# Both full norms: GpSimd adds the eight chunks of squares, TensorE sums one tile

## The diff under test

The squares of the eight chunks are added into the first chunk's tile by GpSimd, one chunk after the other, and TensorE sums that one tile (two matmuls) where it summed eight (sixteen). For the first norm GpSimd's adds stand between its multiplies that make `h2`, and the sums move from inside `finish` to behind `up(0)`. For the final norm, the last two chunks get a PSUM bank and a signal each (the norm's own bank moves from 2 to 4), and ScalarE applies the final scale of a chunk right after its square for the first six chunks, where it did all squares first.

```diff
@@ -228,8 +228,8 @@
         sem(n) for n in ("s_filled", "p_set", "sum_lat", "pv_done", "c_filled", "pc_set"))
     sums_filled, inv_set, oc_set, v_filled, cat_set = sem("sums_filled"), sem("inv_set"), sem("oc_set"), sem("v_filled"), sem("cat_set")
     x_new = [sem("x1_set"), sem("x2_set")]
-    n_sq, n_filled, n_eps, n_pow, n_diag, n_wide = (
-        [sem(f"{n}{i}") for i in (1, 2)] for n in ("n_sq", "n_filled", "n_eps", "n_pow", "n_diag", "n_wide"))
+    n_sq, n_add, n_filled, n_eps, n_pow, n_diag, n_wide = (
+        [sem(f"{n}{i}") for i in (1, 2)] for n in ("n_sq", "n_add", "n_filled", "n_eps", "n_pow", "n_diag", "n_wide"))
     relu_set, hid_set, y_set, stored = sem("relu_set"), sem("hid_set"), sem("y_set"), sem("stored")
 
 
@@ -241,9 +241,9 @@
     source = {"ada": lambda s, i: a["w_ada"][s, i], "gate": lambda i, d: a["w_gate"][i, d], "w_o": lambda k, _: a["w_o"][k], "w1": lambda f, _: a["w1"][f], "w2": lambda f, _: a["w2"][f]}
 
 
-    ACC = (((0, (0, 1)), (1, (2, 3)), (2, (4, 5)), (3, (6, 7))), ((0, (0, 1, 2)), (1, (3, 4, 5)), (3, (6, 7))))
+    ACC = (((0, (0, 1)), (1, (2, 3)), (2, (4, 5)), (3, (6, 7))), ((0, (0, 1, 2)), (1, (3, 4, 5)), (2, (6,)), (3, (7,))))
     HIDDEN = (4, 5, 6, 7)
-    NORM = (7, 2)
+    NORM = (7, 4)
     SUMS = (4, 7)
 
     def v_out(p):
@@ -458,13 +458,21 @@
             nc.gpsimd.tensor_copy(h2[:, :, N:NS], mod[:, SHIFT2, :, :]).then_inc(h2_shift, 1)
             nc.gpsimd.memset(r_row[:, N:NS], 1.0).then_inc(ones_set, 1)
             pool.wait_ge(wide_set, 2)
+            def add_square(i, d):
+                pool.wait_ge(n_sq[i], d + 1)
+                if d > 1:
+                    pool.wait_ge(n_add[i], d - 1)
+                nc.gpsimd.tensor_tensor(sq2[:, 0, :], sq2[:, 0, :], sq2[:, d, :], ALU.add).then_inc(n_add[i], 1)
+
             for i in range(2):
-                if i == 0:
-
-                    for q in range(3):
+                for q in range(4):
+                    if i == 0 and q < 3:
                         cut = slice(2 * q, 2 * q + 2)
                         pool.wait_ge(x_new[0], 4 * q + 4)
                         nc.gpsimd.tensor_tensor(h2[:, cut, 0:N], x1[:, cut, :], gain_wide[:, cut, :], ALU.mult).then_inc(h2_set[q], 1)
+                    for d in (2 * q, 2 * q + 1):
+                        if d:
+                            add_square(i, d)
                 inverse_root(r2[:, i, :], r2[:, i, :], 2, n_eps[i], 2, n_pow[i])
 
         @block.scalar
@@ -548,8 +556,8 @@
                     act.wait_ge(qc_filled, i + 1)
                     nc.scalar.activation(qc[0][:, h:h + 3:2, :], bank[b][:, 0:2 * N].rearrange("p (m n) -> p m n", m=2), ACT.Copy).then_inc(qc_hi, 1)
 
-            def squares(i):
-                for d in range(DC):
+            def squares(i, span=range(DC)):
+                for d in span:
                     act.wait_ge(x_new[i], 2 * d + 2)
                     nc.scalar.activation(sq2[:, d, :], x1[:, d, :], ACT.Square, scale=1.0 / 32.0).then_inc(n_sq[i], 1)
 
@@ -595,10 +603,15 @@
                     act.wait_ge(hid_set, f - 1)
                 for j, cut in KINDS:
                     nc.scalar.activation(relu[:, f % 2, cut], scaled[:, f % 2, cut], ACT.Relu, bias=scaled[:, f % 2, N + j:N + j + 1]).then_inc(relu_set, 1)
-            squares(1)
-
-            for d in range(DC):
+            def final(d):
                 nc.scalar.activation(y[:, d, :], x1[:, d, :], ACT.Copy, scale=cols[:, C_FN + d:C_FN + d + 1]).then_inc(z_set, 1)
+
+            for d in range(DC - 2):
+                squares(1, (d,))
+                final(d)
+            squares(1, (DC - 2, DC - 1))
+            final(DC - 2)
+            final(DC - 1)
             for i in (1, 3):
                 act.wait_ge(y_set, i + 1)
                 nc.scalar.dma_start(a["y"][:, 2 * i:2 * i + 2, :], y[:, 2 * i:2 * i + 2, :]).then_inc(stored, 16)
@@ -1129,13 +1142,11 @@
                     op = mm(bank[mix_bank[r]][:, i * HW:(i + 1) * HW], w_pool[:, g * P:(g + 1) * P], pooled[:, g, :], start=True, stop=True)
                 op.then_inc(mix_filled, 1)
 
-            def square_sums(i, d):
-                pe.wait_ge(n_sq[i], d + 1)
+            def square_sums(i):
+                pe.wait_ge(n_add[i], DC - 1)
                 for j, cut in KINDS:
-                    op = mm(bank[NORM[i]][0:cut.stop - cut.start, 2 * j:2 * j + 2], sq2[:, d, cut], ones[:, 0:2], start=d == 0 and j == 0, stop=d == DC - 1,
-                            skip_group_check=True)
-                if d == DC - 1:
-                    op.then_inc(n_filled[i], 1)
+                    op = mm(bank[NORM[i]][0:cut.stop - cut.start, 2 * j:2 * j + 2], sq2[:, 0, cut], ones[:, 0:2], start=True, stop=True, skip_group_check=True)
+                op.then_inc(n_filled[i], 1)
 
             def root_wide(i):
                 pe.wait_ge(n_diag[i], 2)
@@ -1253,8 +1264,6 @@
                         for d in held:
                             op = mm(acc(i, d), w[:, d * P:(d + 1) * P], moving, start=False, stop=n == len(parts) - 1, skip_group_check=True)
                     op.then_inc(acc_done[i], 1)
-                    for d in ACC[i][g - 1][1] if g and i == 0 else ():
-                        square_sums(i, d)
 
 
             for what, i in STEPS:
@@ -1282,8 +1291,7 @@
                 accumulate(1, w, hid[:, f % 3, :], f == 0)
 
             up(0)
-            for d in ACC[0][-1][1]:
-                square_sums(0, d)
+            square_sums(0)
             up(1)
             root_wide(0)
             for f in range(FC - 2):
@@ -1291,8 +1299,7 @@
                 down(f)
             pe.wait_ge(hid_set, FC - 1)
             finish(1, [(block_in(pe, "w2", f, 0), hid[:, f % 3, :]) for f in (FC - 2, FC - 1)])
-            for d in range(DC):
-                square_sums(1, d)
+            square_sums(1)
             root_wide(1)
```

## The computation

```python
def rmsnorm(x, g):
    xf = x.astype(jnp.float32)
    y = xf * lax.rsqrt(jnp.mean(xf * xf, axis=-1, keepdims=True) + EPS)
    return (y * g.astype(jnp.float32)).astype(x.dtype)

def trunk_layer(x, mod, p, rope, ctx):
    ...
    x = x + gate1 * (jnp.concatenate([attn, pooled], axis=-1) @ w_o)
    h2 = rmsnorm(x, norm2) * (1 + scale2) + shift2
    x = x + gate2 * (jnp.square(jax.nn.relu(h2 @ w1)) @ w2)
    return x, ckv, k_rope

def reference(...):
    ...
    y_prompt = rmsnorm(xc, final_norm)
    y_sample = rmsnorm(xl, final_norm)
```

## Where the time went without the edit

| | |
|---|---|
| median of 3 runs | 310.05 us (309.38 to 324.99) |
| the profiled execution's own time | 310.99 us |
| its span on the slowest core (all cores) | 309.2 us (306.2 to 309.2) |
| TensorE (PE) busy | 284.7 us, 92% |
| VectorE (DVE) busy | 137.8 us, 45% |
| ScalarE (ACT) busy | 70.2 us, 23% |
| GpSimd (POOL) busy | 28.8 us, 9% |
| weights and tokens moved | 76.51 MB, mean 247 GB/s |

### Profiler output for the unedited kernel

How to read it: one execution, slowest core, us unless ns; L and a number is a source line. 1 busy time by engine, 2 the same in 40 slices (tenths; PEclk the granted TensorE clock), 3 DMA queues, 4 the chain that set the end, 5 groups by cost and what they waited for, 6 DMA issues and landing times.

```text
span 309.2 us, 5376 instructions; the slowest of 8 cores (306.2 to 309.2 us)
## 1 busy us (share of the span) xinstructions
PE 284.7 (92%) x2152; PEld 249.1 (81%) x2152; DVE 137.8 (45%) x332; ACT 70.2 (23%) x192; POOL 28.8 (9%) x64
## 2 busy tenths in 40 slices
PE   0689998998999999959999999999999999999992
PEld 0159995897866744546799999999999999999992
DVE  3025485386877239994153342423423414411152
ACT  1108233163400322204302021111111111111143
POOL 1000010173490000001002100000000000000000
PEclk9999999999999999978999999999999999999997
DMA  4999999999458787697072599999999999999202
GB/s 120 311 317 338 334 333 295 290 301 317 174 138 256 187 237 209 210 289 246 8 204 73 142 306 324 336 322 317 315 296 322 310 314 305 316 304 320 85 1 76
DMA packets 24273, 76.51 MB, mean 247 GB/s; under 512 B 3112, under 2 KB 6456, under 8 KB 23992
## 3 DMA queue, kind: packets, MB, share of 16 engines
q1 hardware_dynamic: 23960, 75.87, 79.7%
q10 hardware_dynamic: 288, 0.30, 0.3%
HBM read 75.47 MB, written 0.68 MB: 246 GB/s over the span
## 4 chain that ended last, share of the span: by engine, by line
issue 46%; PE 32%; DMA 8%; DVE 7%; ACT 3%; SPq 2%; POOL 1%; POOLq 0%; DVEq 0%; ACTq 0%
DMA x_then_p<-in_x 6%; PE bank L1021 4%; PE bank L1185 3%; DVE w_qu_then_tokens L710 3%; PE bank L1254 3%; PE bank L1244 3%; PE bank L962 3%; DMA ring<-in_w_gate 2%; PE bank L1158 2%; PE bank L983 2%; PE bank L1069 2%; SPq L297 1%; PE bank L1159 1%; PE bank L1177 1%; PE bank L1135 1%
## 5 line engine op out<-in xcount | busy, mean ns | idle before, releaser
L1276 PE MATMUL bank<-w_qu_then_tokens,ring 128*128 128x146 f32 x512 | 69.2, 287 | 0.0
L1276 PEld LDWEIGHTS bank<-w_qu_then_tokens,ring 128*128 128x128 f32 x512 | 65.8, 189 | 0.0
L1244 PE MATMUL bank<-wg_kv_then_sums,ring 128*128 128x144 f32 x480 | 63.7, 286 | 0.0
L1244 PEld LDWEIGHTS bank<-wg_kv_then_sums,ring 128*128 128x128 f32 x480 | 60.8, 190 | 0.1
L925 DVE TENSOR_TENSOR q_sq_then_scaled<-bank,rope_q_then_root 128x146 f32<-128x146 f32 x32 | 9.8, 309 | 80.2 <-PE bank L1276 72.6
L597 ACT ACTIVATE sq_then_relu<-q_sq_then_scaled 128x128 f32<-128x128 f32 x64 | 19.1, 346 | 103.4 <-DVE q_sq_then_scaled L925 103.4
L962 PE MATMUL bank<-ring,silu 128*32 128x256 f32 x256 | 22.5, 449 | 10.3 <-DMA ring<-in_w_ada 10.3
L962 PEld LDWEIGHTS bank<-ring,silu 128*32 128x32 f32 x256 | 6.2, 116 | 22.9 <-issue 14.9
L562 ACT ACTIVATE x_then_p<-bank 128x512 f32<-128x512 f32 x18 | 10.8, 600 | 51.3 <-PE bank L1180 51.2
L1021 PE MATMUL bank<-wg_kv_then_sums,x_then_p 128*128 128x160 f32 x128 | 21.2, 326 | 0.6 <-DMA x_then_p<-in_x 0.6
L1021 PEld LDWEIGHTS bank<-wg_kv_then_sums,x_then_p 128*128 128x128 f32 x128 | 19.9, 210 | 0.6 <-issue 0.6
(11 more groups left out here) (180 smaller groups left out, 336.8 us busy)
## 6 DMA issues: line engine op xcount, KB each, us to landing
ring<-in_w SPq DMA_DIRECT2D x64, 512.0 KB, 7.1
ring<-in_w_ada SPq DMA_DIRECT2D x32, 512.0 KB, 11.8
ring<-in_w_gate SPq DMA_DIRECT2D x16, 512.0 KB, 5.9
x_then_p<-in_x SPq DMA_DIRECT2D x9, 512.0 KB, 18.1
ring<-in_w_o SPq DMA_DIRECT2D x8, 512.0 KB, 9.9
w_qu_then_tokens<-in_w_u SPq DMA_DIRECT2D x2, 1024.0 KB, 18.5
w_qu_then_tokens<-in_w_q SPq DMA_DIRECT2D x1, 1024.0 KB, 20.9
w_qb_then_gain<-in_w_qb SPq DMA_DIRECT2D x1, 1024.0 KB, 8.2
```

The costliest lines, as they stand in the source:

```text
L1244: op = mm(acc(i, d), w[:, d * P:(d + 1) * P], moving, start=first and any(held[0] == d for _, held in ACC[i]), stop=False, skip_group_chec ...
L1276: op = mm(bank[HIDDEN[f % 4]][:, 0:NS], w[:, c * P:(c + 1) * P], h2[:, c, :], start=c == 0, stop=c == DC - 1)
```

## Measured

The edit saved 0.63% of the run time.

The changed kernel takes 308.64 us (median) against 310.76 us for the kernel before, timed in the same rounds: a ratio of 0.9937 with a 95% interval of 0.992 to 0.9953, that is 2.0 us less (1.5 to 2.5).

What follows compares the result with a forecast made beforehand. TensorE was taken to bound the first norm and MLP, and ScalarE, with the scales between its squares, the final norm: 310.05 - 2.4 + 1.0 = 308.65, stated as 308.7 us, range 307.2 to 310.6.

Steps and rivals of the forecast that it cites:

- The saving at the first norm: First full norm: one tile's sum keeps 0.35 us of 2.78 us of column sums, so 2.4 us leave TensorE's queue.
- GpSimd's adds hide: First full norm: GpSimd's adds should hide behind the output projection's last groups and `up(0)`, at no cost.
- the weight stream might not follow TensorE: MLP: it starts earlier but waits for DMA, leaving only the end's loss: 311.1 us, within 2% (that band's chance 0.96).
- The final norm's loss: Final norm: TensorE's small sum ends near 304.2 instead of 303.23, 1.0 us later.
- ScalarE the limit: Final norm: scales between squares make six chunks at 0.38 + 0.32 us, then two squares, ending at 302.97.
- the add: Final norm: GpSimd's last add follows the squares, estimated at 0.5 us, ending near 303.7.
- the separate bank for the last chunk gains nothing: Final norm: the last chunks wait for VectorE, not the signal, so their separate bank gains nothing.

## Looking back

### Why the prediction was right on the time and wrong at the final norm

The main cause of the measured 2.0 us (ratio 0.9937, 0.992 to 0.9953) is TensorE time that is gone at the first norm. In the kernel before TensorE runs without a gap from the output projection through the MLP, and the sums over eight chunks stood in its queue as four blocks of about 0.70 us, 2.79 us in all; one tile's sum takes 0.52 us with its start. From the first residual step of the first norm to that of the final norm every core takes 2.40 us less (133.87 to 131.47 us). With the first norm's part alone the kernel took 308.07 us, a ratio of 0.9909 (0.988 to 0.9939), with the same 2.40 us in the median over the cores.

**That the time itself came so close is luck.** The forecast of 308.7 us was 310.05 us less 2.4 plus 1.0, that is 1.4 us less than before; measured are 2.0 us less, but from 310.76 us, the median of the kernel before in the rounds of the comparison. The two differences nearly cancel.

**The saving at the first norm, foretold as 2.4 us, was right,** and the reason given holds: sums left TensorE's queue. GpSimd's adds hide behind the last groups of the output projection and the first up projection but for 0.21 us, which TensorE waits for the last of them. That the figure agrees to the decimal is partly luck too: the sum that stays takes 0.52 us and not the 0.35 foretold, and the wait of 0.21 us was not in the sum; against that, the dense matmuls of the same stretch take less. The last four groups of the output projection and the first up projection take 10.43 us together where blocks of sums stand between them, and 10.09 us (161.28 to 171.37) where none does. The chain of waits has a group of sixteen records behind a block of sums, in the kernel before,

```profile
166.20 2.16 PE bank L1254 x16
```

where the changed kernel has 1.97 us for one without. With the sums only moved into one block behind the first up projection, none removed, the kernel became slower, not faster (ratio 1.0053, 1.0028 to 1.0078); most of that is a lower granted clock behind the block, but without it the middle would still not be shorter than before. The position of the sums was not the gain.

**That the weight stream might not follow TensorE, which the prediction named as the way to a slower kernel, did not happen.** With TensorE 2.4 us earlier the DMA share in the MLP is 0.93 as before, and TensorE shows no wait: 120.97 of 120.97 us busy.

**The final norm's loss, foretold as 1.0 us, was right in sign and too large, and its mechanism was wrong.** It measured 0.63 us (8.10 to 8.73 us from the first residual step to the first step on `y`, medians over the cores). The prediction made ScalarE the limit: 0.38 + 0.32 us for a square and a scale, so that squares held up by the scales set the last add. Two sizes failed. First, a square and a scale take 0.52 us from square to square, not 0.70: their durations in the profile, 0.31 and 0.40 us, overlap by 0.19 us, and the 0.38 us is the time of five squares that wait for VectorE, divided by five, where a square by itself takes 0.32. The last square ended 4.18 us after the first residual step, where the prediction had 5.44. Second, the add was taken as 0.5 us, which is its busy time (0.49 us), but each add waits for the one before it to be complete, and seven of them take 4.28 us, 0.61 us from one to the next. So GpSimd's adds in a row set the end, not ScalarE: with all squares made first the adds still took 4.27 us and the end came only 0.11 us earlier; with two adds fewer, and three tiles summed by TensorE, it came 0.87 us earlier. The two errors pull in opposite directions, which is why the forecast loss is not further off. The prediction's addition has slips as well: its own terms put the last square at 303.01 and not 302.97, and one add of 0.5 us behind 302.97 ends near 303.5 and not 303.7, so 0.2 us of its 1.0 have no source; 1.0 less these is still over the measured 0.63.

On the cost of an add the Trainium skill's page "GPSIMD Engine Reference", section "Elementwise — side-by-side cycle accounting", puts an add of two tensors at about 2.6 cycles an element; at the 1.2 GHz which it gives for GpSimd that makes an estimate of 0.31 us for the elements of 144 columns alone. The trace has 0.49 us for one and 0.61 us for one in a row, and the measurement decides.

**A term was missing: TensorE's clock at the end.** The prediction kept the small matmul that spreads the root at its length of before. With the sums gone, TensorE has nothing to do for 3.45 us before its one sum, and when the root is spread its granted clock is 0.50, that is 1.2 GHz: 0.85 us instead of 0.51. On the profiled core of before, where that matmul ran at 0.95, this costs 0.34 us of the 0.94 lost there. Over all cores it costs less, because before it took 0.85 us on four of the eight cores already: of the 0.63 us in the median, 0.58 are the later sum. Core 2 of the kernel before, by stretches (the sums, the wait for the root, its spreading; the columns are PE, PEld, DVE, ACT and POOL busy, TensorE clock, DMA share, GB/s), shows it:

```profile
296.38:299.95 3.57, 3.53 (x34) 3.15 (x32) 1.31 (x7) 3.26 (x12) 0.00 (x0) 1.00 0.00 0
299.95:301.46 1.51, 0.00 (x0) 0.00 (x0) 0.64 (x4) 0.54 (x2) 0.70 (x1) 0.96 0.00 0
301.46:302.35 0.89, 0.85 (x2) 0.50 (x2) 0.00 (x1) 0.00 (x0) 0.00 (x0) 0.50 0.00 0
```

Here the clock fell behind 3.53 us of sums with two columns each and 1.51 us without work. The profiled core had the same sums and a wait of 1.55 us, and its clock stayed at 0.95; what decides between the two is not shown. With throwaway matmuls, whose results nothing reads, in the changed kernel's wait the granted clock at the spreading was 1.00, it took 0.51 us, and the end was 0.32 us shorter in the median, at 8.40 to 8.41 us on every core, so the clock was the cause of the longer spreading. The Trainium skill's page "TensorE: Matmul & The Clock Gate", section "What's actually happening", has the clock at 1.2 GHz when TensorE is idle and at 2.4 GHz when it is busy; the trace agrees on the two levels, 0.50 and 1.00. It does not agree that being busy is enough: with the first norm's sums in one block PE is busy for 3.53 of 3.53 us, the granted clock behind it is 0.52, and the measurement decides.

**That the separate bank for the last chunk gains nothing is borne out up to the last square.** VectorE's sixteen residual steps take 3.49 us without a gap in the changed kernel and 3.48 us before. With the banks and all squares first, the last square ends 3.84 us after the first residual step, against 3.83 us in the kernel before, where chunks 6 and 7 share a bank and ScalarE's order is the same. No run has the separate banks alone.

### What to carry to other kernels

Work taken off an engine that is busy without a gap came back whole here (2.40 us, through 121 us of MLP), while the same change at the end of the kernel, where that engine only waits for its input, put the new engine's row of dependent steps on the path: the sum came 0.58 us later. Shared out, with five adds on GpSimd and three tiles summed on TensorE, the end took 7.86 us, against 8.73 us with seven adds and 8.10 us with none. Cost such a row by its start-to-start pace, each step waiting for the one before (0.61 us), not by the busy time of one (0.49 us); and cost a pair of instructions on a pipelined engine by their starts (0.52 us), not by the sum of their durations (0.71 us). Where a change leaves TensorE idle ahead of a last small matmul, count that matmul at the lower clock (0.85 us and not 0.51 here).

### What the runs showed that was not expected

A block of small matmuls can cost TensorE its clock. With the sixteen sums of the first norm in one block of 3.53 us, in which the profile has PE busy from end to end, the granted clock behind them fell to 0.52 and 0.60, and an up projection took 3.92 us instead of 2.26 (3.58 to 3.93 us over the eight cores). The middle of the kernel became 1.88 us longer, most of it by this. As four blocks of about 0.70 us between dense matmuls the same sums left the clock at 1.00. What it is about the block that brings the clock down is not shown.
